# Key order of the dilation-1 scores, and the place of the transposes and of the copy in an attention step

**Trace summary.** One profiled execution on the slowest core, in us unless ns is written; L12 is line 12 of the kernel. 1 busy time (PEld: TensorE's weight loads), 2 busy tenths in 40 slices (PEclk: granted clock), 3 DMA queues, 4 the chain that ended last, 5 costly groups with the idle time before them and its releaser, 6 DMA issues.

```text
span 3639.2 us, 95036 instructions; the slowest of 8 cores (3622.2 to 3639.2 us)
## 1 busy us (share of the span) xinstructions
PE 3388.6 (93%) x29824; PEld 2392.0 (66%) x29824; DVE 2137.1 (59%) x6590; ACT 1805.4 (50%) x4302; POOL 1013.3 (28%) x1583
## 2 busy tenths in 40 slices
PE   6988888888988976799999999999999999999999
PEld 2556666566666654667767767777677677677776
DVE  4778888888888897644434434444344344444442
ACT  3778888888888887523223223232232232222321
POOL 4443333333333200323222222232222222322320
PEclk9999999999999998899999999999999999999999
DMA  8878777777877669612212113113122131131210
GB/s 253 192 175 184 197 197 200 203 200 206 209 201 197 174 200 295 204 48 65 78 48 88 56 48 95 48 54 89 48 71 72 48 95 48 48 95 48 61 58 24
DMA packets 366553, 447.79 MB, mean 123 GB/s; under 512 B 77808, under 2 KB 280816, under 8 KB 363376
## 3 DMA queue, kind: packets, MB, share of 16 engines
q1 hardware_dynamic: 323120, 333.68, 33.5%
q0 software_dynamic: 6080, 38.80, 5.3%
q10 hardware_dynamic: 36864, 69.22, 5.3%
HBM read 320.33 MB, written 160.07 MB: 132 GB/s over the span
## 4 chain that ended last, share of the span: by engine, by line
PE 78%; DVE 8%; issue 6%; DMA 4%; ACT 3%; POOL 1%; SPq 1%; DVEq 0%; ACTq 0%; POOLq 0%
PE pg L1248 32%; PE pm L1262 8%; PE mm L1262 8%; PE mm L266 7%; PE tpf L715 4%; PE sps L704 4%; DVE ssb L771 3%; PE mm L1230 3%; PE pm L1230 3%; PE mm L271 3%; PE pv L733 2%; DVE PT L781 2%; ACT P L799 1%; PE sps L700 1%; PE mm L1220 1%
## 5 line engine op out<-in xcount | busy, mean ns | idle before, releaser
L799 ACT ACTIVATE P<-ssb,usb 128x256 bf16<-128x256 f32 (+1 forms) x2048 | 857.5, 491 | 214.9 <-DVE usb L771 208.7
L1248 PE MATMUL pg<-h2T,Wg 128*128 128x256 bf16 x5632 | 732.5, 273 | 1.5 <-DVE h2T L1456 1.5
L1248 PE MATMUL pg<-h2T,Wu 128*128 128x256 bf16 x5632 | 731.9, 273 | 0.0
L1326 ACT ACTIVATE sg<-pg 128x256 f32<-128x256 f32 x704 | 264.7, 381 | 837.1 <-PE pg L1248 836.3
L1483 DVE TENSOR_TENSOR actT<-pg,sg 128x256 bf16<-128x256 f32 x704 | 295.4, 423 | 632.0 <-ACT sg L1326 626.8
L1248 PEld LDWEIGHTS pg<-h2T,Wg 128*128 128x128 bf16 x5632 | 547.0, 98 | 83.3 <-issue 1.6
L1248 PEld LDWEIGHTS pg<-h2T,Wu 128*128 128x128 bf16 x5632 | 552.1, 98 | 64.9
L266 PE MATMUL mm<-hT,Wp 128*128 128x512 bf16 x1792 | 441.2, 384 | 12.4 <-ACT Wp L462 4.7
L771 DVE CUSTOM_DVE_ANT_0 ssb<-sps,mkB 128x256 f32<-128x256 f32 (+1 forms) x1024 | 367.9, 415 | 133.9 <-PE sps L704 87.7
L715 PE MATMUL tpf<-idb_t,P 128*128 128x128 bf16 x3920 | 309.5, 221 | 124.2 <-DVE PT L781 119.4
L715 PEld LDWEIGHTS tpf<-idb_t,P 128*128 128x128 bf16 x3920 | 248.3, 99 | 203.8 <-issue 177.6
(11 more groups left out here) (97 smaller groups left out, 4562.5 us busy)
## 6 DMA issues: line engine op xcount, KB each, us to landing
ublk<-usb ACTq DMA_DIRECT2D x128, 264.0 KB, 4.5
udil<-usb ACTq DMA_DIRECT2D x128, 264.0 KB, 5.4
uo<-ublk SPq DMA_DIRECT2D x64, 528.0 KB, 6.8
uo<-udil SPq DMA_DIRECT2D x64, 528.0 KB, 7.3
x<-x SPq DMA_DIRECT2D x64, 512.0 KB, 4.2
y<-x SPq DMA_DIRECT2D x64, 512.0 KB, 2.9
xt<-x SPq DMA_DIRECT2D x63, 512.0 KB, 6.5
qkt<-ob SPq DMA_DIRECT2D x208, 128.0 KB, 4.3
```

Source lines behind the costliest of these rows:

```text
L799: ins = act.activation(out=at["P"][J % 3][:, t, lo:256], in_=at["ssb"][(2 * J + pair) % 3][:, t % 2, lo:256], func=AF.Exp, scale=-1.0, bia ...
L1248: ins = pe.matmul(pg[n % NPG][:, w, :], lhsT=W[:, k, f * 128:(f + 1) * 128], rhs=h2T[R % 2][:, k, :], start=(k == 0), stop=(k == 7))
L1326: act.activation(out=sg[n % 2][:], in_=pg[n % NPG][:, 0, :], func=AF.Silu).then_inc(s_sg, 1)
```

**Timings so far.**

| what | us |
|---|---|
| time, median of 3 runs (lowest to highest) | 3637.77 (3635.81 to 3641.18) |
| time of the profiled execution | 3640.28 |
| its span on the slowest core | 3639.2 |
| TensorE busy with matmuls | 3388.6 |
| VectorE busy | 2137.1 |
| ScalarE busy | 1805.4 |
| GpSimd busy | 1013.3 |
| transposes of P (L715), busy | 309.5 |
| copy of the transposed P (L781), busy, 512 of 0.686 us each | 351.2 |

**Reference program.**

```python
DILATED_BRANCHES = ((128, 1), (512, 4), (2048, 16))   # window, dilation
...
    s = jnp.einsum('nkgbqd,nkbsd->nkgbqs', qb, kw).astype(jnp.float32)
    ...
    if bias is not None:
        b = bias.astype(jnp.float32)[:, jnp.clip(delta, 0, n_back)]
        s = s + b.reshape(1, Hkv, G, 1, BLOCK, 2 * BLOCK)
    s = jnp.where(mask, s, -jnp.inf)
    m = jnp.max(s, axis=-1)
    ...
    p = jnp.exp(s - m[..., None])
    denom = jnp.sum(p, axis=-1)
    o = jnp.einsum('nkgbqs,nkbsd->nkgbqd', p, vw.astype(jnp.float32)) / denom[..., None]
```

**Modification.** Three places are touched. The keys of dilation 1 are read as `p r g j` in place of `p g j r`: 16 residues, in each of them the groups of 64 in order, in each group four stored elements side by side. The columns of the scores in PSUM are then ordered by residue modulo 16, and the maximum reads them with a stride of 16 floats, so that what it writes and everything behind it have the order of before. In a step, TensorE's transposes of the job two back stand between the two pairs of scores and no longer behind the second. VectorE's copy of that job stands between the two pairs of maxima and no longer behind the second.

```diff
--- before.py
+++ after.py
@@ -533,7 +533,7 @@
 
             if kind == "A" or br == 0:
                 k = kt[:, kk + off - (128 if whole else 0):kk + off + 128]
-                return k if kind == "A" else k.rearrange("p (g r j) -> p g j r", r=16, j=4)
+                return k if kind == "A" else k.rearrange("p (g r j) -> p r g j", r=16, j=4)
             if kind == "C":
                 k = kt[:, 0 if whole else kk:2 * kk]
                 return k.rearrange("p (g r j) -> p g r j", r=16, j=4)[:, :, off, :]
@@ -739,11 +739,11 @@
             if part == 0:
                 if i < NJ:
                     pe_scores(i, 0)
+                if 0 <= i - LT < NJ:
+                    pe_trans(i - LT)
             elif part == 1:
                 if i < NJ:
                     pe_scores(i, 1)
-                if 0 <= i - LT < NJ:
-                    pe_trans(i - LT)
             elif 0 <= i - LP < NJ:
                 pe_pv(i - LP)
 
@@ -768,9 +768,11 @@
             dve.wait_ge(s_sc, m + 1)
             for t in (2 * pair, 2 * pair + 1):
                 lo = 0 if has_prev(kind, T, br, q, t) else 128
-                dve.tensor_tensor_reduce(out=at["ssb"][m % 3][:, t % 2, lo:256],
-                                         in0=sps[m % NSPS][:, t % 2, lo:256],
-                                         in1=mask[:, lo:256], scale=-0.125 if kind == "A" else -1.0,
+                out, in0, in1 = at["ssb"][m % 3][:, t % 2, lo:256], sps[m % NSPS][:, t % 2, lo:256], mask[:, lo:256]
+                if kind == "B" and br == 0:
+                    out, in1 = (v.rearrange("p (m r) -> p m r", r=16) for v in (out, in1))
+                    in0 = in0.rearrange("p (r m) -> p m r", r=16)
+                dve.tensor_tensor_reduce(out=out, in0=in0, in1=in1, scale=-0.125 if kind == "A" else -1.0,
                                          scalar=nsink_t[:, 2 * c + h:2 * c + h + 1] if kind == "A" else 3.0e38,
                                          op0=ALU.add, op1=ALU.min, accum_out=neg_max(J, t)).then_inc(s_max, 1)
 
@@ -782,12 +784,10 @@
                             in_=tpb[:].rearrange("p t k q -> p (t k q)")).then_inc(s_cp, 1)
 
         def dve_step(i, part):
-            if part < 2:
-                if i < NJ:
-                    dve_max(i, part)
-                return
-            if 0 <= i - LT < NJ:
+            if part == 1 and 0 <= i - LT < NJ:
                 dve_copy_pt(i - LT)
+            if part < 2 and i < NJ:
+                dve_max(i, part)
 
         def act_exp(J, pair):
             u, kind, T, c, br, q, h = jobs[J]
```

**Effect.**

| | before | after |
|---|---|---|
| undisturbed executions, us | 3635.8 to 3641.8 | 3691.5 to 3693.4 |
| time of the profiled execution | 3640.28 | 3691.50 |
| its span on the slowest core | 3639.2 | 3690.5 |
| VectorE / ScalarE busy | 2137.1 / 1805.4 | 2136.8 / 1840.8 |
| last multiplication by v starts at | 1502.5 | 1553.9 |

What follows compares the result with a forecast made beforehand. It took attention beside the projection to be bound by TensorE and VectorE waiting in turns, no engine full. 3638 less 27 (key order) and less 20 (copy wait) gave about 3592 us, range 3560 to 3636.

Steps and rivals of the forecast that it cites:

- No engine is full, and the time goes in turns: Attention beside the input projection, roughly 180 to 1450 us: TensorE busy 357 us of 400, TensorE and VectorE waiting alternately.
- The scores of dilation 1 would fall to the rate of dilation 16: TensorE's 256-column scores: 400 ns down to 296, about 0.45 us a job, 128 jobs, up to 58 us less.
- Half of TensorE's saving would show: Key order, attention beside the projection: VectorE nearly as full, so 25 to 30 us of up to 58 us shows.
- VectorE might read with a stride of 16 floats much more slowly: Dilation-1 maxima on VectorE: at 600 ns for 421, slower, near 3665 us; slower in all had chance 0.14.
- Most of the 116 us wait for the copy would go: TensorE's transposes in attention: copy near 0.7 us earlier, transposes only 0.2 to 0.5 us; counted as 20 us.
- The second pair of exponentials starts 0.69 us later behind the copy: ScalarE in each attention step: a delay of 0.69 us, mostly absorbed since ScalarE is behind by about as much.
- The second scores now stand behind the transposes: TensorE's order in an attention step: transposes move up by one pair of scores, 0.2 to 0.5 us; no cost counted.
- The stronger way to be slower: Strided PSUM reads by VectorE in dilation 1's maxima, ending near 3665 us; slower in all had chance 0.14.
- 92 us: Cost on VectorE of dilation 1's 512 maxima, if strided reads took 600 ns for 421.
- a gain of 47 us: The forecast's two gains in attention: 27 us from the key order and 20 us from the shorter copy wait.

Runs made afterwards that it cites:

- run 64: Not a follow-up run or kernel: in "the next run 64 elements on", a run is four keys side by side, and the next lies 64 elements on.

**Why the prediction was wrong: the chain through the evacuation of pv was not followed.**

Main cause: VectorE's copy, set between the two pairs of maxima, delays the second exponentials by up to the 0.69 us that it takes; ScalarE's evacuation of pv stands behind them, and TensorE may not multiply by v again before it. That wait rose from 21 to 206 us between 200 and 1500 us, while TensorE's wait for the copy fell by only 94 us (116 to 22), and by 1350 us only 434 of the 512 jobs had had their copy, in place of 457. With the copy early, the transposes as before and the new key order, the wait was 228 us and the time 3690 to 3696 us. With the whole change and the evacuation moved between the exponentials, and nothing else altered, the wait was 29 us and the time fell from 3692 to 3578 us. Not all of that fall is the cure: where the copy and the transposes stood late, the same move of the evacuation gained 21 to 27 us.

- **No engine is full, and the time goes in turns, TensorE waiting for VectorE and the reverse.** Right as to the rows: TensorE, VectorE and ScalarE were busy 357, 344 and 340 us of 400. The turns were taken to be between TensorE and VectorE; the third member, ScalarE, was put aside.
- **The scores of dilation 1 would fall to the rate of dilation 16.** Right in mechanism: 400 to 273 ns, even below the 295 ns of dilation 16. The Trainium skill, SBUF — State Buffer, section Door 1: The DMA port swizzle, says that reads run at full rate with at least two hits in each 16-byte line. The old order, every fourth bf16, made two such hits and still took 400 ns; the measurement decides. The new order takes four side by side, and ran as contiguous keys do.
- **Half of TensorE's saving would show, 25 to 30 us.** Too much: with the key order alone the kernel was 0.9964 of before, 13 us, out of 128 jobs times 0.46 us, 59 us. TensorE waited more, 133.9 us for 116.2, for VectorE's copy.
- **VectorE might read with a stride of 16 floats much more slowly.** It did not: 419 to 420 ns for 421, a mean over maxima of which half are strided, and none took over 426 ns.
- **Most of the 116 us wait for the copy would go, worth 20 us.** The wait went (22.2 us), the time did not. (A pair of maxima takes 0.68 us because two start 0.34 us apart; two of 421 ns, as the prediction had it, would be 0.84 us.) The failed step is the next one.
- **"The second pair of exponentials starts 0.69 us later behind the copy, which ScalarE ... mostly absorbs."** This is where it failed. ScalarE stopped 383 times for 213. It was not asked what stands behind the second exponentials on ScalarE, and who waits for it. With the copy early and the transposes as before the kernel took 3690 to 3696 us, the whole loss. The path was to be read ahead of time: the trace before had 39 waits of the multiplication by v for the evacuation, so its slack was already near zero in some steps.
- **The second scores now stand behind the transposes.** The prediction gave this no cost, and there was none with the early copy. With the copy late the transposes waited for it 302 times with the second scores behind them, and the kernel took 3700 to 3703 us, by an estimate from the pace of the last jobs (3.2 us each for 68 jobs, 2.6 us in the changed kernel) 40 us of it through a granted clock of 0.50.
- **The stronger way to be slower.** The prediction named strided reads, at 3665 us; its own terms (half of what 92 us exceed a gain of 47 us by) give about 3660. A slower outcome came, by another way: the evacuation behind the delayed exponentials was not among its reasons to be slower.

All pv results lie in one PSUM bank. The Trainium skill, Perfetto Trace Analysis, section Matmuls, advises rotating groups through different banks so that an evacuation overlaps the next group. This trace shows the side without rotation: with one bank the waits came to 206 us, and to 29 us, still with one bank, when the evacuation stood earlier. The kernel's tiles take all eight banks, and a second one for pv was not tried. Nor were the two moves run with the old key order.

**What to carry to other kernels.**

When an instruction is moved earlier on an in-order engine, list what now stands behind it, follow each of these through the next engine to the last thing that waits, and look for a wait on that path which is short but frequent: it has no slack to give. Reordering several engines is one change, not several: the same two moves cost some 70 us with the evacuation late and gained 19 us with it early. And a wait that vanishes (116 to 22 us) proves nothing about the time until the other waits have been added up.

**What the hardware showed that was not expected.**

A moving operand read at every fourth bf16 took 400 ns for 256 columns; four side by side, the next run 64 elements on and after four runs back to the neighbouring residue, took 273, like contiguous keys (273 to 275). VectorE read PSUM with a stride of 16 floats at the pace of contiguous reads (419 to 420 ns against 421). The granted clock came out differently with the order of the work: with the copy late and the transposes early all eight cores showed 0.50 to 0.51 from 1350 to 1530 us, near the end of attention, while with both early the slowest core's clock stayed between 0.67 and 1.00 in the 20 us stretches from 1340 to 1560 us.
